# Attention scores spread into the dense products of the first mixer of a two-layer block

### Which function is being tuned?

```python
h = rms_norm(x, mix_norm_pre[l]); proj = h @ w_in[l]
q, kc, vc, ksl, vsl, kw, vw, gt, pin, u, v = jnp.split(proj, IN_SPLITS, axis=-1)
kc = compress(k_cmp, ...); vc = compress(v_cmp, ...)       # gelu(blocks @ w1 + b1) @ w2 + b2, 15 blocks
pc = masked_softmax(q @ kc.T + cbias, cdist >= 0)          # compressed keys, 8 heads in 2 groups
ps = masked_softmax(q @ ks.T + sbias, ...)                 # selected keys
pw = masked_softmax(q @ kw.T + win_bias, ...)              # window keys
out_a = g0 * (pc @ vc) + g1 * (ps @ vs) + g2 * (pw @ vw)
out_b = pool_mixer(pin, pool_w, pool_scale)
out_c = gelu(u) * (causal(w_s) @ layer_norm(gelu(v)) + b_s)
x = x + rms_norm(concat(out_a, out_b, out_c) @ w_out, mix_norm_post)
m = rms_norm(mem, mem_norm_kv); k = m @ w_mk; v = m @ w_mv # memory attention follows
```

### Which lines change?

Single heads' scores go to the accumulator banks (new `fills` in front) in plain order: heads 0 to 3 of t=0 between the units pool and u, heads 4 to 7 within u, heads 0 to 3 of t=1 within v, heads 4 to 7 within mk 0, one after each fourth of 16 steps. The memory's transposes and the first product of compression move between u and v, the second product into v, the third behind v. The compressed scores follow mk 0 and mk 1. Pooling and gating come behind mk 1, directly before mv. VectorE's and ScalarE's programs are put in the matching order: ScalarE drains mk 0 and mk 1 between batches of four heads' exponentials. The high part of the memory's rows moves into x_normed, and the slots of the split weights change.

```diff
     norm("mix")
-    tiles.extend((n,) for n in ("q0", "q1", "bias_row", "kcvc", "kskw", "vsvw", "gates", "pool", "u", "v"))
+    tiles.extend((n,) for n in ("q0", "q1", "bias_row", "kcvc", "kskw", "vsvw", "gates", "pool", "u"))
     norm("memkv")
-    tiles.extend((("cmp_parts",), ("cmp_h",), ("cmp_kv",)))
+    tiles.extend((("cmp_parts",), ("cmp_h",), ("v",), ("cmp_kv",)))
     for t in range(TT):
+        tiles.append(("mk", t))
         tiles.extend(("cmp_s", t, g) for g in range(GROUPS))
-        tiles.extend(("s", t, h) for h in HEAD_ORDER)
     tiles.extend((("pool_out",), ("sgu_out",)))
-    tiles.extend(("mk", c) for c in range(2))
     tiles.extend(("cmp_pT", t) for t in range(TT))
     tiles.extend(("pT", t, h) for h in range(HEADS) for t in range(TT))
...
-    fills = []
+    fills = [("s", t, h) for t in range(TT) for h in range(HEADS)]
...
-        xn = sb("x_normed", [P, TT, D])
+        with nc.sbuf_tensor("x_normed", [P, TT, D], F32) as xn:
+            pass
+        xn_split = ctx.enter_context(nc.sbuf_tensor("x_normed_split", [P, TT * D], F32R))
...
-                 "memkv": (cut_split(24576, KD, SEQ), cut_split(3072, KD, SEQ)),
+                 "memkv": (xn_split[:, :].rearrange("p (k t) -> p k t", k=KD), cut_split(3072, KD, SEQ)),
...
-        phases = ((SPLIT_INPUTS, (None, 20480, 8704)), (("mk", "mv"), (None, 20480)),
+        phases = ((SPLIT_INPUTS, (None, 20480, 8704, None, 20480, None, 20480)), (("mk", "mv"), (None, 20480)),
...
-        LAST_OF_UNIT.update({"cmp_w1k": full(("cmp_h",)), "cmp_w1v": full(("cmp_h",))})
+        LAST_OF_UNIT.update({"cmp_w1k": full(("cmp_parts",)), "cmp_w1v": full(("cmp_parts",))})
...
             drain(("u",), uT, halves(("u",)), ACT.Gelu_apprx_tanh).then_inc(reader(("u",)), 1)
-            drain(("v",), v_g, halves(("v",)), ACT.Gelu_apprx_tanh).then_inc(reader(("v",)), 1)
-            high_rows("memkv")
+            high_parts(upto(("mk", 0)))
             drain(("cmp_parts",), cmp_parts, bank(("cmp_parts",))[:, 0:2 * P].rearrange("p (v d) -> p v d", v=2)
                   ).then_inc(reader(("cmp_parts",)), 1)
+            high_rows("memkv")
             act.wait_ge(*full(("cmp_h",)))
             b1 = parc("cmp_b1")
             for kv in range(2):
                 ins = act.activation(cmp_hT[:, kv, 0:30], bank(("cmp_h",))[:, 32 * kv:32 * kv + 30],
                                      ACT.Gelu_apprx_tanh, bias=b1[:, kv:kv + 1])
             ins.then_inc(reader(("cmp_h",)), 1)
+            drain(("v",), v_g, halves(("v",)), ACT.Gelu_apprx_tanh).then_inc(reader(("v",)), 1)
             high_parts(upto(("mk", 1)))
 
-            n = 0
-            for t in range(TT):
-                for h in HEAD_ORDER:
-                    n += 1
-                    act.wait_ge(first_max, n)
-                    act.wait_ge(*drained(("s", t, h)))
-                    if h == 0:
-                        act.wait_ge(neg_max, t + 1)
+            def head_exps(t, heads):
+                for h in heads:
+                    act.wait_ge(first_max, HEADS * t + h + 1)
+                    act.wait_ge(*acc_drained(("s", t, h)))
                     for j in range(2):
                         ins = act.activation(probs[t][h][:, j, :], probs[t][h][:, j, :], ACT.Exp, scale=-1.0,
                                              bias=soft[:, t, 0, h, j + 1:j + 2], accum_out=soft[:, t, 1, h, j + 1:j + 2])
                     ins.then_inc(exped, 1)
+            for t in range(TT):
+                head_exps(t, range(HEADS // 2))
+                high_parts(upto(("mv", 0)) + t)
+                drain(("mk", t), kmT[:, 2 * t:2 * t + 2, :], halves(("mk", t))).then_inc(reader(("mk", t)), 1)
+                head_exps(t, range(HEADS // 2, HEADS))
+                act.wait_ge(neg_max, t + 1)
+                act.activation(cmp_p[:, t, :, 0:NCMP], cmp_p[:, t, :, 0:NCMP], ACT.Exp).then_inc(exped, 1)
...
+            low_parts(upto("u"))
+            dve.memset(cmp_bias[:, 0, :, :], MASKED).then_inc(cmp_biases, 1)
+            dve.memset(cmp_p.rearrange("p t h c -> p (t h c)"), 0.0).then_inc(scored, 1)
+            dve.wait_ge(bias_tile_in, 16)
+            dve.wait_ge(cmp_biases, 1)
+            for t in range(TT):
+                first = P * t + P - CMP_LEN
+                n = first // CMP_STRIDE + 1
+                dve.tensor_copy(cmp_bias[:, t, :, 0:n], toeplitz[:, :, 0:first + 1:CMP_STRIDE][:, :, ::-1]
+                                ).then_inc(cmp_biases, 1)
+            def score_heads(t, heads):
+                n = P * (t + 1)
+                for h in heads:
+                    f = ("s", t, h)
+                    dve.wait_ge(*acc_filled(f))
+                    for j in range(2):
+                        ins = dve.tensor_tensor_reduce(probs[t][h][:, j, :], acc(f)[:, n * j:n * j + n],
+                                                       toeplitz[:, h, 0:n][:, ::-1], -1.0, LARGEST, ALU.add, ALU.min,
+                                                       soft[:, t, 0, h, j + 1:j + 2])
+                        if j == 0:
+                            ins.then_inc(first_max, 1)
+                    ins.then_inc(acc_read, 1)
+            def compressed_scores(t):
+                for g in range(GROUPS):
+                    name = ("cmp_s", t, g)
+                    hs = slice(HG * g, HG * g + HG)
+                    dve.wait_ge(*full(name))
+                    dve.tensor_tensor(cmp_p[:, t, hs, 0:NCMP],
+                                      bank(name)[:, 0:HG * NCMP].rearrange("p (h c) -> p h c", h=HG),
+                                      cmp_bias[:, t, hs, :], ALU.add).then_inc(reader(name), 1)
+                dve.wait_ge(*drained(("cmp_s", t, 0)))
+                dve.wait_ge(*drained(("cmp_s", t, 1)))
+                link(dve.tensor_reduce(soft[:, t, 0, :, 0], cmp_p[:, t, :, 0:NCMP], AX, ALU.max))
+                link(dve.tensor_scalar(soft[:, t, 0, :, 0], soft[:, t, 0, :, 0], MASKED / 2, -1.0, ALU.max, ALU.mult))
+                dve.tensor_tensor(cmp_p[:, t, :, 0:NCMP], cmp_p[:, t, :, 0:NCMP],
+                                  soft[:, t, 0, :, 0:1].broadcast_to([P, HEADS, NCMP]), ALU.add).then_inc(neg_max, 1)
+            score_heads(0, range(0, 4))
             low_parts(upto("v"))
+            score_heads(0, range(4, HEADS))
             scale_rows("memkv", lambda t: xn[:, t, :])
             drain_norm("memkv")
-
+            for t in range(TT):
+                score_heads(1, range(2 * t, 2 * t + 2))
+                for half in range(2):
+                    low_rows("memkv", t, half)
+            low_parts(upto(("mk", 0)))
             for t in range(TT):
                 dve.wait_ge(*drained(("v",)))
-                link(dve.bn_stats(soft.rearrange("p t a h b -> p (t a h b)")[:, 6 * t:6 * t + 6], v_g[:, t, :]))
-                dve.bn_aggr(stats[:, 2 * STATI[("sgu", t)]:2 * STATI[("sgu", t)] + 2],
-                            soft.rearrange("p t a h b -> p (t a h b)")[:, 6 * t:6 * t + 6]).then_inc(sgu_stat, 1)
+                link(dve.bn_stats(v_moments[:, t, :], v_g[:, t, :]))
+                dve.bn_aggr(stats[:, 2 * STATI[("sgu", t)]:2 * STATI[("sgu", t)] + 2], v_moments[:, t, :]).then_inc(sgu_stat, 1)
+            score_heads(1, range(4, HEADS))
+            low_parts(upto(("mk", 1)))
+            dve.wait_ge(scored, 1)
+            for t in range(TT):
+                compressed_scores(t)
-            for t in range(TT):
-                for h in HEAD_ORDER:
-                    name = ("s", t, h)
-                for half in range(2):
-                    low_rows("memkv", t, half)
-                low_parts(upto(("mk", 0)) + t)
...
                     for k in range(KD):
+                        if between is not None:
+                            between(KD * c + k)
                         ins = split_matmul(ps[:, SEQ * c:SEQ * c + SEQ], lambda p: w[:, p, k, P * c:P * c + P],
...
             split_pair(("pool",), "mix", "pool")
-            split_pair(("u",), "mix", "u")
-            split_tall(("v",), "v", "mix")
-            norm_T("memkv", 2)
...
+            def score_head(t, h):
+                f = ("s", t, h)
+                if FILL[f] >= 4:
+                    pe.wait_ge(acc_read, FILL[f] - 3)
+                n = P * (t + 1)
+                pe.matmul(acc(f)[:, 0:2 * n].rearrange("p (j s) -> p j s", j=2), qT[head_rows(h), h % HG, P * t:P * t + P],
+                          keysT[head_rows(h), :, 0:n], start=True, stop=True).then_inc(acc_full, 1)
...
-                for h in HEAD_ORDER:
-                    ps = open_tile(("s", t, h))
-                    n = P * (t + 1)
-                    pe.matmul(ps[:, 0:2 * n].rearrange("p (j s) -> p j s", j=2), qT[head_rows(h), h % HG, P * t:P * t + P],
-                              keysT[head_rows(h), :, 0:n], start=True, stop=True).then_inc(tile_full, 1)
+            def within_u(step):
+                if step % 4 == 2:
+                    score_head(0, 4 + step // 4)
+            def within_v(step):
```

(105 more changed lines are left out.)

### What did one profiled run look like?

How to read it: one execution, slowest core, us unless ns; L and a number is a source line. 1 busy time by engine, 2 the same in 40 slices (tenths; PEclk the granted TensorE clock), 3 DMA queues, 4 the chain that set the end, 5 groups by cost and what they waited for, 6 DMA issues and landing times.

```text
span 905.9 us, 14015 instructions
## 1 busy us (share of the span) xinstructions
PE 850.8 (94%) x5884; PEld 755.2 (83%) x5884; DVE 559.7 (62%) x808; ACT 405.9 (45%) x555; POOL 121.2 (13%) x163
## 2 busy tenths in 40 slices
PE   5998999999989999999999859899979899999998
PEld 5996877798879999999959848688758799999996
DVE  4348865637367877777567958756565755555552
ACT  4347442463436444444334715346254354444440
POOL 0134000210020000000015995110000000000000
PEclk9996999999999999999999969899999999999999
DMA  7974344453346655555324422201124176555531
GB/s 264 316 215 164 118 148 164 141 198 111 122 134 215 233 186 186 186 187 183 116 71 145 142 91 93 93 3 49 55 85 140 47 247 226 189 190 191 190 116 47
DMA packets 92346, 135.83 MB, mean 150 GB/s; under 512 B 4435, under 2 KB 76763, under 8 KB 92156
## 3 DMA queue, kind: packets, MB, share of 16 engines
q1 hardware_dynamic: 90428, 129.68, 43.3%
q10 hardware_dynamic: 1120, 2.62, 0.9%
q0 software_dynamic: 736, 2.63, 0.8%
HBM read 133.34 MB, written 1.06 MB: 148 GB/s over the span
## 4 chain that ended last, share of the span: by engine, by line
PE 77%; DVE 10%; POOL 6%; ACT 3%; issue 2%; DMA 2%; SPq 0%; POOLq 0%; DVEq 0%; ACTq 0%
PE work L2107 35%; PE acc L2107 23%; PE work L2063 3%; POOL arena L843 2%; POOL arena L844 2%; PE work L2084 2%; DVE split_extra_slot L1403 1%; DVE arena L1694 1%; DVE split_operands L1403 1%; PE work L2052 1%; PE work L2713 1%; PE work L2278 1%; DMA weight_ring<-in_w_up 1%; ACT hT L913 1%; PE work L2395 1%
## 5 line engine op out<-in xcount | busy, mean ns | idle before, releaser
L1403 DVE TENSOR_TENSOR split_operands<-weight_ring,split_operands 128x2048 fp32r<-128x2048 f32 x74 | 169.8, 2297 | 116.2 <-ACT split_operands L933 115.9
L2107 PE MATMUL work<-split_operands 128*128 128x256 f32 x1872 | 230.5, 284 | 0.0
L2107 PEld LDWEIGHTS work<-split_operands 128*128 128x128 f32 x1872 | 227.6, 192 | 2.9 <-issue 1.5
L2107 PE MATMUL acc<-split_operands 128*128 128x512 f32 x840 | 197.5, 391 | 2.7 <-DVE split_operands L1530 1.4
L933 ACT ACTIVATE split_operands<-weight_ring 128x2048 fp32r<-128x2048 f32 x74 | 141.2, 1911 | 115.7 <-PE acc L2107 46.2
L2107 PEld LDWEIGHTS acc<-split_operands 128*128 128x128 f32 x840 | 156.0, 188 | 35.4 <-issue 2.3
L2107 PE MATMUL work<-split_operands,split_extra_slot 128*128 128x256 f32 x1056 | 133.3, 286 | 3.5 <-DVE split_extra_slot L1403 3.5
L2107 PEld LDWEIGHTS work<-split_operands,split_extra_slot 128*128 128x128 f32 x1056 | 130.6, 194 | 5.3 <-issue 4.1
L1403 DVE TENSOR_TENSOR split_extra_slot<-weight_ring,split_extra_slot 128x2048 fp32r<-128x2048 f32 x34 | 78.0, 2293 | 29.2 <-ACT split_extra_slot L933 28.8
L920 ACT ACTIVATE arena<-work 128x512 f32<-128x512 f32 (+1 forms) x65 | 35.4, 550 | 126.6 <-PE work L2107 76.8
L933 ACT ACTIVATE split_extra_slot<-weight_ring 128x2048 fp32r<-128x2048 f32 x34 | 64.8, 1907 | 30.1 <-PE acc L2107 11.6
(11 more groups left out here) (321 smaller groups left out, 913.1 us busy)
## 6 DMA issues: line engine op xcount, KB each, us to landing
weight_ring<-in_mlp_w SPq DMA_DIRECT2D x32, 1024.0 KB, 5.3
weight_ring<-in_w_up SPq DMA_DIRECT2D x22, 1024.0 KB, 5.1
weight_ring<-in_w_in SPq DMA_DIRECT2D x20, 1024.0 KB, 6.0
weight_ring<-in_w_down SPq DMA_DIRECT2D x11, 1024.0 KB, 4.9
weight_ring<-in_w_out SPq DMA_DIRECT2D x8, 1024.0 KB, 4.9
weight_ring<-in_w_mk SPq DMA_DIRECT2D x4, 1024.0 KB, 5.5
weight_ring<-in_w_mv SPq DMA_DIRECT2D x4, 1024.0 KB, 5.5
weight_ring<-in_w_mq SPq DMA_DIRECT2D x4, 1024.0 KB, 5.1
```

Of the source, the lines that this page charges most:

```text
L1403: dve.tensor_tensor(slot[:, 1, :], weights(split_units[i], 2048), slot[:, 0, :], ALU.subtract).then_inc(low_ready, 1)
L2107: ins = pe.matmul(out, lhs(p), rhs(q), start=(start and n == 0), stop=(stop and n == 2))
```

### How long did it take before?

| what | value |
|---|---|
| median of 3 executions | 911.01 us (910.57 to 911.07) |
| profiled execution: its own time | 907.88 us |
| profiled execution: span | 905.9 us |
| mean granted TensorE clock | 0.972 |
| busy: TensorE / VectorE / ScalarE / GpSimd | 850.8 / 559.7 / 405.9 / 121.2 us |
| share of the chain that ended last: TensorE / VectorE | 77% / 10% |
| dense units kcvc to v | 28 to 66.6 us |
| transposes of memory, compression, scores, pooling and gating | 66.6 to 93.7 us |
| mk 0 and 1, then mv | 93.7 to 105.5, to 127.3 us |

### What happened to the run time?

The edit cost 1.5% of the run time.

| what | before | after |
|---|---|---|
| median | 910.79 us (910.11 to 911.07) | 923.25 us (922.89 to 925.38) |
| profiled execution: its own time, its span | 907.88, 905.9 us | 923.33, 921.4 us |
| from the end of the unit pool to the end of mv, by the chain of waits | 72.3 us (55.0 to 127.3) | 87.8 us (53.4 to 141.2) |

The ratio is 1.0154 (95% interval 1.0114 to 1.0195), 12.5 us by the medians. The two profiled executions differ by more, 15.45 us, since the one before the change was 2.9 us under its median. The stretch from pool to mv is 15.5 us longer. Their causes were not sought.

What follows compares the result with a forecast made beforehand. The prediction took TensorE to bound the kernel between v and mk 0 (27.1 us, busy for 24.0). About 6.0 us removed and 9.0 added gave +3.0, so 914.0 us, range 909.8 to 917.5.

Steps and rivals of the forecast that it cites:

- the scores issued alone: All score heads, 32 instructions unpaired at full clock: 10.4 us, against an estimated 13 before.
- The waits: Before transposes, mk 0, compressed scores and mv 0, plus lateness in mv: mostly waits for in-order VectorE, +9.0 us.
- The lost pairing: Scores: 512 columns take 0.51 us paired at the low clock, some 0.43 unpaired at full clock, a small gain.
- The strongest way to the other side: VectorE keeps up, waits before mk 0 and mv 2 us, not 6.5, full clock: about 909.0 us; chance of faster 0.23.
- the forecast's 6.0 us of removal: Between v and mk 0: 3.1 us of idling goes, scores and small products gain little; about 6.0 us removed.

### Why was the prediction wrong?

The change took the kernel from 910.8 to 923.25 us, where 914.0 was forecast with 917.5 as the upper end. The direction and the places of the waits were right. The step that failed is the clock: the sum had no term for the low clock behind the waits it forecast, and that cost 7.2 us. A second term, the scores issued alone, was too small: 10.4 us were forecast, and they took 12.8 with 2.4 more in the dense matmuls beside them.

**Main cause: waits for VectorE in front of dense units, with the low clock behind them.** (A dense unit is 48 matmuls on one unit of weights, whose low part VectorE has to make first.) TensorE idled 2.9 us before mk 0, 1.2 and 0.9 around the first compressed scores and 3.8 before mv 0. With VectorE's and TensorE's orders mended, and every score still issued alone, the ratio to the kernel before fell from 1.0154 to 1.0037: 10.6 of 14 us. **Second cause: scores issued alone.** With the heads issued in pairs, one of each group, at half as many places, and the waits left in, the ratio was 1.0056. Part of that gain was clock too, and the intervals of the two mends overlap (1.0022 to 1.0052 and 1.0026 to 1.0086), so which cause weighs more is not shown with certainty. Both mends together gave 903.13 us, ratio 0.9948.

Point by point, for the stretch from pool to mv (15.5 us longer):

- **The waits, forecast at 9.0 us** (0.5 before the transposes, 2.8 before mk 0, 1.5 around the compressed scores, 3.7 before mv 0, 0.5 of lateness in mv): measured 0.9, 2.9, 2.1 and 3.8, and none in mv. With scraps TensorE was idle for 9.8 us of the stretch (87.9 long, 78.1 busy). This step held.
- **The clock behind the waits: the missing term.** The prediction's sum took every dense unit at full clock; it named "full clock" in the dense stretch only as a condition of the way to the other side, without a price. After the waits the first 7.4 us of mk 0 stood at 0.58, the first 5.7 of mk 1 at 0.50 and the first 3.5 of mv 0 at 0.51. With the waits filled by extra matmuls all three ran at 1.00, and the stretch from mk 0's start to its last step fell from 13.8 to 11.0 us, mk 1 from 8.6 to 5.9; with an estimated 1.7 at mv 0 (3.5 us at half the clock) that is 7.2 us. In time the fill gave back 5 by the ratios and 6.0 in the trace, since mv became only 0.4 us shorter: its second and third unit then waited for their low parts. The Trainium skill, "TensorE: Matmul & The Clock Gate", section "Why this matters for your kernels", warns of idle gaps between bursts of matmuls as a cause of the slower clock. Here the low clock did follow the waits in three places. But those around mk 1 were only 1.2 and 0.9 us, and in another kernel a wait of 2.8 us before mk 0 was followed by 1.00, so a gap's length alone did not decide it.
- **The scores, forecast at 10.4 us unpaired:** 12.8 at full clock. The rate was taken from a run of equal full-height matmuls (0.43 us for two instructions of 256 columns), but a head of that size, on 64 rows, took 0.63 us alone inside a dense unit, and 0.48 among its own kind. The Trainium skill, "TensorEngine Tiling (Array Packing)", section "Key Properties", says that a change of the tiling mode drains the engine. That fits the extra 0.15 us beside the full-height matmuls, but no run here separates the drain from other causes.
- **The dense matmuls beside the scores, forecast at nothing.** Twelve of them between two heads took 1.63 us, where 12 in a unit without heads took 1.46. The 48 of a unit came to 6.7 us in u and v, and 6.8 in mk 0 with the waits filled, against 5.9: 2.4 us in all.
- **The lost pairing** was seen and taken as harmless, since 10.4 us at full clock stood against an estimated 13 for the pairs at the low clock. Measured, the single heads' 12.8 us gained nothing. What the comparison hid is that paired and at full clock the heads take 6.7 us. That was in plain sight in the profile before, as 0.51 us for a paired instruction of 512 columns at the low clock: half of it at full clock is 0.26, not 0.43.
- **The strongest way to the other side** (2 us of waits before mk 0 and mv together, full clock, 909 us) didn't come about; it needed what the mended order brought: VectorE making mk 0's low part before the scores of t=1, and mv 0's before the last compressed scores. With that order the waits there came to 0.6 us, with 1.7 more inside mv, and the clock was full, yet the ratio was 1.0037 and not below 1: full clock was not enough while the scores stood alone.

With the forecast's 6.0 us of removal, corrected by 2.4 for the scores and by 2.4 for the matmuls beside them, plus 9.8 of waits and 7.2 of clock, the sum is 15.8 against the 15.5 us measured.

The theory held during the experiments, that pairing alone would give under 3 us, was wrong too: it gave about 9 by the ratios and 11.3 in the trace, since it took 6.1 us of scores and about 1 of the matmuls beside them away and brought back 4.0 of clock in mk 0 and mk 1. How the clock's part of that would repeat in another layout isn't settled. Making the low parts early alone gave only 3 us by the ratios: the gating product then waited 2.1 us for a bank that ScalarE drains late, and the wait before mv 0 stayed.

### What carries over to other kernels?

Work that is moved into the gaps of a dense stream brings its reader's order with it: list, for each engine that prepares the next dense unit, what now stands in its program ahead of that preparation, and price each wait with the low clock of the unit behind it (here 9.8 us of waits and 7.2 of clock). Moved instructions must also keep their neighbours: of two matmuls on 64 rows issued as a pair the second was free, also inside a dense unit, and issuing them one by one doubled their cost (12.8 us against 6.7). A product whose reader also prepares the next unit belongs one unit earlier: with pooling and gating before mk 1, and not right before mv, the kernel took 7.5 us less.

### What did the runs show of the hardware?

- Two matmuls of 64 rows in different halves of the array, issued back to back, took the time of one: 1.06 us for two heads and 1.05 for one. The Trainium skill, "TensorE: Matmul & The Clock Gate", section "The mechanism" (of packing small matmuls), describes such overlap for distinct row groups; this trace agrees.
- A half-height fp32 matmul between full-height ones cost more than in a row of its kind: 0.63 against 0.48 us for a head of 256 columns.
- Full-height matmuls next to such a head took longer as well: 12 between two heads 1.63 us, 12 of a unit without heads 1.46, both at full clock.
- A wait of 2.9 us was followed by a clock of 0.58 in one kernel, one of 2.8 us by 1.00 in another; waits of 1.2 and 0.9 us, with the short compressed scores between them, were followed by 0.50.
